# Ends of layers in a two-layer encoder: block ends without the GpSimd drain, row requests moved into the experts' block, and a new order of the first norms and weight splits

## The diff under test

Blocks are opened without the GpSimd drain. The sync engine asks for the rows of tiles 0, 1 and 2 within the experts' block (it waits for tile 0's rows before it asks for tile 2's), where it asked for tile 0's alone. ScalarE runs one Sqrt with an unused result after the last expert. Tile 0 is normed before anything else is done on tile 1 by VectorE, and the three weight splits, which stood ahead of tile 0, follow tiles 0, 1 and 2.

```diff
-            return ctx2.enter_context(nc.Block())
+            return ctx2.enter_context(nc.Block(no_gpsimd_drain=True))
...
                     act.wait_ge(down_done, 1 + EXPERTS)
+                    act.activation(stats[:, 0, 19:20], ident[:, 0:1], ACT.Sqrt)
                     act.wait_ge(before.extras_ready, 1)
...
             def first_rows(self, sp):
+
                 self.fetch_rows(sp, 0)
+                self.fetch_rows(sp, 1)
+                self.rows_here(sp, 0)
+                self.fetch_rows(sp, 2)
...
-                    for t in range(1, TILES):
-                        self.rows_here(sp, max(t - 2, 0))
+                    for t in range(3, TILES):
+                        self.rows_here(sp, t - 2)
...
                 def act_norm(act, t):
                     norm_root(act, t, var_ready, root_ready)
+                    apply(act, t)
+
+                def apply(act, t):
                     if t not in whole:
                         norm_apply(act, rows[t], t, scale_ready, normed)
...
+                    scale_first(act, 0)
+                    scale_first(act, 1)
+                    act_norm(act, 0)
                     if not last:
-                        for i in range(3):
-                            split_w(i)
-                    scale_first(act, 0)
-                    for t in range(TILES):
+                        split_w(0)
+                    for t in range(1, TILES):
                         if t + 1 < TILES:
                             scale_first(act, t + 1)
-                        if t >= 1:
+                        if t >= 2:
                             act_norm(act, t - 1)
+                        if t < 3 and not last:
+                            split_w(t)
                         if t >= 3 and not last:
                             keep_tile(t - 3)
...
+                    add(dve, 0)
+                    moments(dve, chain, 0)
+                    finish(dve, chain, 0)
                     if not last:
-                        for i in range(3):
-                            split_w(i)
-                    for t in range(TILES):
+                        split_w(0)
+                    for t in range(1, TILES):
                         add(dve, t)
-                        if t >= 1:
+                        if t >= 2:
                             finish(dve, chain, t - 1)
                         moments(dve, chain, t)
+                        if t < 3 and not last:
+                            split_w(t)
                         if t >= 3 and not last:
                             keep_tile(t - 3)
```

## The computation

```python
D_MODEL, SEQ, DEPTH = 1024, 1024, 2        # 32 experts, top 2 of one group

def layer_norm(x, g, b):
    mu = jnp.mean(x, axis=-1, keepdims=True)
    var = jnp.mean(jnp.square(x - mu), axis=-1, keepdims=True)
    return (x - mu) * lax.rsqrt(var + LN_EPS) * g + b

def reference(x, ...):
    for layer in range(DEPTH):
        mix = ab_mixer(x, ...) if layer % 2 == 0 else c_mixer(x, ...)
        x = layer_norm(DEEPNORM_ALPHA * x + mix, ln_gain[layer, 0], ln_bias[layer, 0])
        ffn = hier_moe(x, ...)     # every row: weighted sum of two experts' rows
        x = layer_norm(DEEPNORM_ALPHA * x + ffn, ln_gain[layer, 1], ln_bias[layer, 1])
    return x
```

## Where the time went without the edit

| what | value |
|---|---|
| time, median of 3 runs | 2470.8 us (2467.22 to 2473.37) |
| span of the profiled execution | 2469.1 us |
| TensorE matmul busy | 2280.9 us (92%) |
| VectorE busy | 1796.8 us (73%) |
| ScalarE busy | 1363.1 us (55%) |
| GpSimd busy | 259.7 us (11%) |
| experts' rows, 512 KB a request, issue to landing (median of 32) | 5.2 us |
| layer 1's end: gain and bias of one tile on GpSimd (two TENSOR_TENSOR) | 2.35 us each |
| layer 1's end: ScalarE's apply of one tile (L1001) | 1.24 us |
| layer 1's end: first ACT_TABLE_LOAD (L989) | 1.28 us at 2428.18 |

### One profiled run, no edit

The page is one execution under the profiler, slowest core; times in us unless marked ns, Lnnn a source line. Parts: engine busy times, 40 slices in busy tenths (PEclk is TensorE's granted clock), DMA queues, the critical chain, the costliest instruction groups (busy, mean ns, idle before and its releaser), DMA issues. The chain is left out here.

```text
span 2469.1 us, 33857 instructions
## 1 busy us (share of the span) xinstructions
PE 2280.9 (92%) x12788; PEld 1877.8 (76%) x12788; DVE 1796.8 (73%) x2520; ACT 1363.1 (55%) x1660; POOL 259.7 (11%) x238
## 2 busy tenths in 40 slices
PE   7999998989999999994799999988989999999990
PEld 6777886877888888883577877867778888888870
DVE  4565556568999999997555555556579999999986
ACT  3454446026777777773344444443047777777753
POOL 0000000001111111112400000000011121111105
PEclk9999999989999999997899999999989999999995
DMA  4010004228999999997311111105059999999975
GB/s 129 22 31 27 26 10 120 114 95 354 389 382 378 385 383 386 385 356 258 136 37 46 37 37 37 37 35 174 35 209 404 395 399 392 389 382 373 376 289 208
DMA packets 155146, 534.31 MB, mean 216 GB/s; under 512 B 39232, under 2 KB 79192, under 8 KB 105832
## 3 DMA queue, kind: packets, MB, share of 16 engines
q1 hardware_dynamic: 136208, 498.45, 53.6%
q0 software_dynamic: 18432, 33.60, 3.6%
q10 hardware_dynamic: 344, 0.08, 0.0%
HBM read 515.21 MB, written 50.39 MB: 229 GB/s over the span
## 5 line engine op out<-in xcount | busy, mean ns | idle before, releaser
L352 DVE TENSOR_TENSOR arena<-arena,arena 128x2048 fp32r<-128x2048 f32 (+1 forms) x458 | 955.1, 2115 | 79.7 <-ACT arena L1840 56.7
L1840 ACT CAST arena<-arena 128x2048 fp32r<-128x2048 f32 x384 | 716.1, 1918 | 134.9 <-PE psum L1617 120.1
L1617 PE MATMUL psum<-arena,arena 128*128 128x512 f32 x3072 | 732.6, 394 | 0.0
L1617 PEld LDWEIGHTS psum<-arena,arena 128*128 128x128 f32 x3072 | 568.4, 188 | 114.2 <-issue 0.4
L642 PE MATMUL psum<-arena,arena 128*128 128x512 f32 x2016 | 511.7, 405 | 8.2 <-DVE arena L352 7.6
L642 PEld LDWEIGHTS psum<-arena,arena 128*128 128x128 f32 x2016 | 373.8, 191 | 103.5 <-issue 16.6
L1628 PE MATMUL psum<-arena,arena 128*128 128x512 f32 x1536 | 363.5, 393 | 2.8 <-DVE arena L352 2.8
L1628 PEld LDWEIGHTS psum<-arena,arena 128*128 128x128 f32 x1536 | 290.4, 189 | 66.1 <-DVE arena L352 4.5
L352 DVE TENSOR_TENSOR arena<-psum,arena 128x512 fp32r<-128x512 f32 (+1 forms) x186 | 161.1, 873 | 106.8 <-ACT arena L763 55.1
L780 ACT ACTIVATE arena<-arena,arena 128x640 f32<-128x640 f32 (+4 forms) x192 | 120.0, 626 | 194.4 <-DVE arena L876 143.1
L343 PE MATMUL psum<-ident,arena 128*128 128x128 f32 x1024 | 151.5, 289 | 65.8 <-POOL arena L1009 25.5
(11 more groups left out here) (165 smaller groups left out, 1553.0 us busy)
## 6 DMA issues: line engine op xcount, KB each, us to landing
arena<-in_moe_w_gate SPq DMA_DIRECT2D x128, 1024.0 KB, 8.5
arena<-in_moe_w_up SPq DMA_DIRECT2D x128, 1024.0 KB, 7.9
arena<-in_moe_w_down SPq DMA_DIRECT2D x128, 1024.0 KB, 7.1
arena<-expert_rows SPq DMA_DIRECT2D x32, 512.0 KB, 5.2
x_rows<-arena SPq DMA_DIRECT2D x24, 512.0 KB, 2.9
arena<-x_rows SPq DMA_DIRECT2D x24, 512.0 KB, 7.8
arena<-in_c_w_in SPq DMA_DIRECT2D x24, 512.0 KB, 4.2
arena<-in_x SPq DMA_DIRECT2D x16, 512.0 KB, 7.5
```

The costliest lines, as they stand in the source:

```text
L352: return eng.tensor_tensor(tile, src, high.bitcast(F32), ALU.subtract)
L1617: mm = pe.matmul(bank(o), cs[:, c * P:(c + 1) * P], ws[:, c * FF:(c + 1) * FF], start=(k == 0 and c == 0), stop=(k == 2 and c == CH - 1))
L1840: act.copy(w_hi[w][:, cols], self.raw[w][:, cols]).then_inc(hi_ready[w], 1)
```

## A guess before measuring

TensorE was taken to bound all but the layers' ends, VectorE layer 0's and GpSimd layer 1's. 3.8 us lost and 2.6 us saved made +1.2 us: 2472 us, range 2466 to 2477, within 0.3% at 0.89.

## On the chip

New time over old: 1.0030, so close to no change.

| | before | after |
|---|---|---|
| time, median of 6 runs each | 2469.61 us (2467.22 to 2473.37) | 2477.28 us (2474.73 to 2480.58) |
| ratio to before, 95% interval | | 1.0030 (1.0019 to 1.0042) |
| span of the profiled execution | 2469.1 us | 2473.0 us |
| layer 0's end: last expert matmul to first projection | 1137.65 to 1190.23: 52.58 us | 1135.12 to 1196.51: 61.39 us |
| layer 1's end: last expert matmul to the program's end | 2407.33 to 2469.1: 61.77 us | 2411.90 to 2473.0: 61.10 us |

The kernel became 7.7 us slower. The two ends account for it: +8.8 us in layer 0 and -0.7 us in layer 1, +8.1 us together. The spans differ by only 3.9 us because the profiled execution of after was the fastest of its six (2474.73 us), and because the stretches outside the two ends were shorter in it: 2.5 us before layer 0's last expert matmul and 1.7 us between the two ends.

The account below looks back on a forecast made before the run.

Parts of the forecast that it names:

- 2.6 us saved at layer 1's end: Layer 1's end, bound by GpSimd: tiles 0 and 1 arrive earlier, 2.9 us saved, less 0.3 for the later scale.
- 3.8 us lost at layer 0's: Layer 0's end, bound by VectorE: waits, a dearer third split and a later start delay the first projection by 3.8 us.
- the waits that the new order makes on VectorE: Layer 0's end: VectorE waits 0.3 us for the root and 2.3 for the first weight copy; third split costs 0.6 more.
- the first scale was put 0.3 us later in layer 1: Layer 1's end: rows, tile 2's requests and barrier put the first scale at about 2419, where it started at 2418.66.
- leaving out the drain gains next to nothing: Between blocks: the sync engine waits for tile 0's rows instead, so dropping the 5.29 us drain hardly shortens either end.
- the strongest way to a slower kernel: Both ends: root reloads the table, layer 1 saves only 1.3 us, layer 0 loses 7.5; 2477 us, slower given 0.05.

## Afterwards

### Why the prediction was wrong

The forecast was no change, 2472 us, as the sum of 2.6 us saved at layer 1's end and 3.8 us lost at layer 0's. Measured was 2477.28 us against 2469.61, 1.0030 times as long (1.0019 to 1.0042). Layer 1's end moved by -0.7 us and layer 0's by +8.8.

**Main cause: the new order at layer 0's end.** Before, VectorE ran without a gap there, and in both kernels it decides when the first projection of layer 1 starts; from tile 4's add to that projection it was 17.75 or 17.76 us in the traces of all six kernels. The new order lengthened VectorE's stretch up to tile 4's add from 22.26 to 28.49 us. With the old order put back and all else of the change kept, the stretch took 22.26 us again and the kernel 2470.46 us, 1.0004 times the time before (0.9993 to 1.0015). The later start stayed in that run, with an added table load and late rows: layer 0's end was still 3.1 us longer than before, too little for the time to show. So it is the smaller part, and the order the larger. The 8.86 us lost until tile 4's add come apart into a start that is 2.63 us later, 3.13 us of waits, 2.70 us of contention with GpSimd, and 0.40 us that no run assigns.

**Right: the waits that the new order makes on VectorE.** It was said that VectorE would wait 0.3 us for tile 0's root, 2.3 us for the first weight copy, which ScalarE makes only behind the apply, and 0.6 us for the third. The trace has 0.27, 2.24 and 0.62.

**Wrong step 1: the sum for layer 0's end had no term for slower splits.** It added up only waits and a later start (0.3 + 2.3 + 0.6 + 0.6 = 3.8 us), and so priced a split, VectorE's subtraction of 128x1024, at 1.2 us wherever it stands. Ahead of tile 0, GpSimd is idle and three splits take 3.50 us. Between the tiles GpSimd multiplies the tile just normed, and the first and third split took 2.61 and 2.53 us. In a run with GpSimd's work on tiles 0 and 1 cut to 8 of 1024 columns, all three took 1.2 us and the stretch was 2.70 us shorter. That is the largest part of the 5.1 us that the forecast missed at this end. The times fit, to within 0.15 us, one engine that waits for the other: GpSimd's multiplication ran from 1156.67 to 1159.02, the split from 1157.49 to 1160.10, that is 1.08 us past the multiplication's end; GpSimd's next one began at 1159.10 and took 3.21 us instead of 2.35. The Trainium skill, "SBUF — State Buffer", section "Who interferes with whom", says that a VectorE instruction with two inputs in SBUF (the on-chip memory in which the rows and weights lie) contends with a GpSimd instruction that reads SBUF, and that the ports which the two share are an exclusive lock. The traces agree, with 2.61 us beside GpSimd's work and 1.23 without it.

**Wrong step 2: the first scale was put 0.3 us later in layer 1, and VectorE's start 0.6 us later in layer 0.** Counted from the first request for rows, they came 2.38 and 2.63 us later. In both, 1.28 us of it is a table load ahead of the first scale, for which the forecast had no term. The forecast took the early Sqrt for a saving; without it this load was gone and only the one at tile 0's root was left, which is hidden behind VectorE's moments. The early Sqrt stands ahead of a conditional loop that holds a Silu, so the two ways that lead into the next block may end with different tables loaded; that the load is added for this reason is inferred from the code, and no run shows it. The remaining 1.1 and 1.35 us are the rows and the sync engine: it waits for tile 0's rows, asks for tile 2's, and only then lets the block open. The forecast had counted these, but summed them wrongly: its 4.8 us behind the second request (2413.37), 0.8 us for tile 2's requests and 0.4 us for the barrier make 2419.4, 0.7 us behind the old 2418.66 and not 0.3. The rows themselves were nearly as forecast, 5.41 and 5.46 us behind the first request against about 5.2.

**Right in part: layer 1's end.** GpSimd was said to get tile 0 7.5 us and tile 1 14.8 us behind the first scale, with a gap in between; it was 7.56 and 14.45, with 2.12 us of idle time. That saved 3.2 us where the forecast counted 2.9, and the late scale took 2.4 of them back. The saving was credited to the new order, and that was wrong too: with the old order and the early requests GpSimd's last instruction ended 42.82 us behind the first scale, with the new order 42.91 us, before 46.07. It was the early requests that saved it: with the blocks opened without the drain and nothing else changed it was 45.95 us.

**Right: that leaving out the drain gains next to nothing.** With the blocks opened without it and nothing else changed, the kernel took 2468.48 us, 0.9997 times the time before (0.9987 to 1.0006). Counted from the first request, VectorE's first split came 4.3 us sooner, but tile 4's add only 0.4 us: tile 1's and tile 2's rows are asked for one behind the other, and their scales waited 3.94 and 2.10 us for them.

Named as the strongest way to a slower kernel was 2477 us, from a table reloaded at the first root, at a cost of 1.28 us, and weight copies 2.3 us late at all three splits. The time came out there largely by chance: the reload at the root was hidden, the copies were late by 2.24, 0 and 0.62 us, and neither the contention with GpSimd nor the table load ahead of the first scale was in it.

### What to carry to other kernels

On an engine that runs without a gap, moving work between its tasks gains nothing by itself, and can lose: ask which wait each moved instruction meets in its new place, and what the other engines do at that moment. Here a VectorE subtraction with two inputs in SBUF was cheap where GpSimd was idle (1.2 us) and dear beside its multiplications (2.6 us), so look at GpSimd's row in the timeline before you move one. An early barrier is worth only what the data behind it allow: see when the second and third transfer land before you price it. The same holds for a table loaded early: look at which loads the trace has afterwards, since here the early Sqrt added one of 1.28 us where it was in the way.

### What the runs showed of the hardware that was not expected

- A two-input VectorE subtraction of 128x1024 in SBUF took 1.2 us alone and 2.5 to 2.6 us when it began within a GpSimd multiplication; the GpSimd instruction behind it took 3.21 us instead of 2.35. The kernel without the early Sqrt has the same times.
- A table load cost its 1.28 us and next to nothing more: in layer 1's end it began at 2424.30, and the scale behind it at 2425.60. From tile 0's rows to the first scale it was 2.63 us with this load and 1.34 without it.
- GpSimd's DRAIN at the end of a block took 5.29 us in both layers, where it stood behind the last indirect DMA of the experts, and 0.38 us in the shortest of the five that the kernel before ran.
- Tile 0's rows were there 5.20 and 5.29 us behind their request when nothing was asked for behind them (in the kernel whose blocks open without the drain and are otherwise as before), and 5.4 to 7.5 us when tile 1's requests followed at once, in eight ends of layers of four kernels. Why the spread is so wide stays open.
